# Index scores finished in PSUM, ties by one comparison, q rotated by GpSimd, and the scores of two heads in one stretch of matmuls

**Trace summary.** How to read it: one execution, slowest core, us unless ns; L and a number is a source line. 1 busy time by engine, 2 the same in 40 slices (tenths; PEclk the granted TensorE clock), 3 DMA queues, 4 the chain that set the end, 5 groups by cost and what they waited for, 6 DMA issues and landing times.

```text
span 228.7 us, 2794 instructions; the slowest of 8 cores (225.2 to 228.7 us)
## 1 busy us (share of the span) xinstructions
PE 201.8 (88%) x948; PEld 161.2 (70%) x948; DVE 150.6 (66%) x331; ACT 124.0 (54%) x208; POOL 125.0 (55%) x60
## 2 busy tenths in 40 slices
PE   7799999779999937999999996861999999998990
PEld 7588887567658816888888896851667787876970
DVE  1467304694979989961979988899105647676624
ACT  3576778854255062432756576721336859866431
POOL 1034000405928999138099993299858785994400
PEclk9889999999999995999999999996558999999999
DMA  5999999673158192460514894241422554765002
GB/s 114 310 307 334 339 333 308 234 227 62 37 184 266 43 310 62 62 214 1 92 35 153 315 294 136 94 171 47 139 93 90 171 177 146 245 185 186 0 0 92
DMA packets 13726, 37.77 MB, mean 165 GB/s; under 512 B 2176, under 2 KB 4608, under 8 KB 13712
## 3 DMA queue, kind: packets, MB, share of 16 engines
q1 hardware_dynamic: 13568, 37.34, 52.8%
q10 hardware_dynamic: 144, 0.26, 0.3%
HBM read 34.38 MB, written 0.52 MB: 153 GB/s over the span
## 4 chain that ended last, share of the span: by engine, by line
PE 42%; DVE 20%; ACT 11%; DMA 9%; SPq 8%; issue 7%; DVEq 0%; ACTq 0%
PE banks L517 12%; PE banks L518 10%; PE banks L519 10%; DMA wraw<-units 9%; ACT junk_low L869 4%; PE banks L731 3%; SPq L372 3%; PE banks L744 3%; DVE VP L1012 3%; SPq L354 2%; ACT junk_high L869 2%; DVE ge L1102 2%; DVE cand L1104 2%; PE banks L615 2%; DVE key L1055 1%
## 5 line engine op out<-in xcount | busy, mean ns | idle before, releaser
L454 POOL TENSOR_TENSOR wlo<-wraw,whi 128x1024 fp32r<-128x1024 f32 x26 | 68.4, 2647 | 60.3 <-ACT whi L776 50.2
L776 ACT ACTIVATE whi<-wraw 128x1024 fp32r<-128x1024 f32 x24 | 24.6, 1051 | 11.5 <-DMA wraw<-units 11.4
L517 PE MATMUL banks<-whi,xh 128*128 128x512 f32 x72 | 29.2, 405 | 0.0
L518 PE MATMUL banks<-wlo,xh 128*128 128x512 f32 x72 | 28.7, 399 | 0.0
L519 PE MATMUL banks<-whi,xl 128*128 128x512 f32 x72 | 28.6, 397 | 0.0
L517 PE MATMUL banks<-xh,whi 128*128 128x512 f32 x64 | 25.8, 404 | 1.6 <-DVE Kf L1001 1.3
L519 PE MATMUL banks<-xh,wlo 128*128 128x512 f32 x64 | 25.6, 401 | 0.0
L518 PE MATMUL banks<-xl,whi 128*128 128x512 f32 x64 | 25.6, 399 | 0.0
L869 ACT ACTIVATE junk_high<-key,cand 128x512 bf16<-128x512 int16 x16 | 11.5, 722 | 20.6 <-DVE cand L1104 11.6
L1153 DVE CUSTOM_DVE_ANT_0 Pr<-banks,bias 128x1024 f32<-128x1024 f32 x8 | 9.8, 1221 | 13.5 <-PE banks L731 8.3
L869 ACT ACTIVATE junk_low<-key,cand 128x512 bf16<-128x512 f32 x16 | 11.5, 722 | 9.8 <-DVE cand L1104 8.3
(11 more groups left out here) (200 smaller groups left out, 481.0 us busy)
## 6 DMA issues: line engine op xcount, KB each, us to landing
wraw<-units SPq DMA_DIRECT2D x30, 512.0 KB, 3.8
rows<-x_rows SPq DMA_DIRECT2D x8, 512.0 KB, 18.0
xraw<-xT SPq DMA_DIRECT2D x7, 512.0 KB, 10.7
more_raw<-units SPq DMA_DIRECT2D x5, 512.0 KB, 3.4
whi_raw<-units SPq DMA_DIRECT2D x4, 512.0 KB, 4.7
iqraw<-w_iq SPq DMA_DIRECT2D x2, 520.0 KB, 20.3
adm<-admit SPq DMA_DIRECT2D x2, 512.0 KB, 4.8
xg<-own_T SPq DMA_DIRECT2D x1, 520.0 KB, 4.7
```

The source lines that it names most:

```text
L454: g.tensor_tensor(unit_lo(n), unit_raw(n), unit_hi(n).bitcast(F32), ALU.subtract).then_inc(S["w_lo"], 1)
L517: mm(acc, lh, rh, start=first, stop=False)
L518: mm(acc, lh, rl_, start=False, stop=False)
L776: A(unit_hi(n), unit_raw(n), ACT.Copy).then_inc(S["v_w_hi"] if n in V_UNITS else S["w_hi"], 1)
```

**Starting point.**

- median of 3 runs: 234.85 us (232.13 to 235.49)
- the profiled execution's own time: 230.51 us
- its span, first to last instruction, slowest core: 228.7 us
- span of the other cores: 225.2 to 228.7 us
- PE busy / weight loads: 201.8 us (88%) / 161.2 us
- DVE, ACT, POOL busy: 150.6, 124.0, 125.0 us
- chain that ended last, by engine: PE 42%, DVE 20%, ACT 11%, DMA 9%

**Computes.**

```python
xn = rms_norm(x, norm_pre_g)
proj = xn @ w_in          # h, b, c, z_conv, q, k, v, z_attn, q_idx, k_idx, w_idx
y_conv = b * causal_conv3(c * h) * silu(z_conv)
q, k, q_idx, k_idx = rotary on the first 16 of every 64 dims
score[t,s] = sum over 4 index heads of w_idx[t,h] * relu(q_idx[t,h] . k_idx[s])
score = where(s < (t // 64 + 1) * 64, score, -inf)
sel = the 256 best keys of every query (lax.top_k: of equal scores the first)
o = softmax(q . k[sel] * 64 ** -0.5) @ v[sel]     # 8 heads of 64
y = concat(y_conv, o * silu(z_attn)) @ w_out
out = x + rms_norm(y, norm_post_g)
```

**Modification.**

- **Scores.** The relu writes back into the PSUM bank. DVE adds the heads from PSUM into `key`, the first one onto `adm`, which now holds 0 for admissible keys and -3.39e38 for others; the last head's sum goes back into PSUM, where it is scaled; sign mask and exclusive-or make `key`. This is done by halves of 512 keys. The low part of the index query gets 64 rows of zeros, so that both matmuls of a score have 128 rows. On ACT the rounding of unit 6 moves behind the index key.
- **Order of the logits.** Pieces 3 to 5 run ahead of the first unit of q, 6 and 7 right behind it.
- **q.** GpSimd rotates it, behind the split of unit 11. Its transposes move behind tiles 0 to 2 of v, and the small matmul, which waits for q's rest, from tile 3 to tile 4. Task Q moves from step 7 to step 20, B from 11 to 23, R from 5 and 6 to 7 and 8, V by 2 to 5 steps; V6 and V7 stand behind the last step.
- **Ties.** ACT computes `over` = 4096 x (key - cand), into space of x that is free once v is done; one comparison of `mC - need` with it replaces two operations. `hT` moves behind `bias`. POOL waits for `bias` ahead of unit 21.
- **v** is stored as all high parts, then all rests; its rest is one operation, and the output of a head is added up in rows 0 to 63 for every head.
- **Attention scores.** One S covers two heads: the matmuls of the even head (rows 0 to 63) and the odd head (rows 64 to 127) alternate, into banks 0, 1 and 5, 6. The tables of the three engines are written anew around this, and the convolution stands behind unit 31.

```diff
-DVE_STEPS = steps("""u m0 m1 m2 p0 ga r0 r1 m3 p1 o0 r2 r3 o1 m4 p2 gz m5 p3 r4 r5 o2 p4 o3 gb m6 p5 yq
+DVE_STEPS = steps("""u m0 m1 m2 p0 r0 ga r1 m3 p1 o0 r2 m4 p2 r3 o1 gz m5 p3 o2 r4 gb m6 p4 r5 o3 yq m7 p5 o4 r6 p6 o5 r7 p7 o6 o7""")
-CONV_AFTER = 27
+CONV_AFTER = 31
-TASKS = {3: ["P"], 5: ["R4", "R5"], 6: ["R6", "R7"], 7: ["Q"], 11: ["B"], 13: ["V0"], 14: ["V1"], 15: ["V2"], 17: ["V3"],
-         20: ["V4"], 23: ["V5"], 27: ["H20"], 30: ["V6"], 31: ["V7"]}
+TASKS = {3: ["P"], 7: ["R4", "R5"], 8: ["R6", "R7"], 17: ["V0"], 18: ["V1"], 19: ["V2"], 20: ["Q"], 22: ["V3"],
+         23: ["B"], 25: ["V4"], 27: ["V5"], 28: ["H20"], 32: ["V6", "V7"]}
...
+            pool.wait_ge(S["rope_loaded"], 32)
+            pool.wait_ge(S["iq_rope"], 6)
+            pool.wait_ge(S["q_ready"], 1)
+            rotate(pool, g, qs[:], HEADS, S["q_rope"])
...
+                if n == POOL_UNITS[1]:
+                    pool.wait_ge(S["bias_ready"], 1)
                 split_unit(n)
...
                 if j >= 3:
-                    pe.wait_ge(S["relu_ready"], j - 2)
+                    pe.wait_ge(S["key_step"], j - 2)
...
-                mm(pb[IDX_BANKS[j % 3]], qiL[0:HD, h, :], kiH[0:HD, cols], start=False, stop=True).then_inc(S["logit_psum"], 1)
+                mm(pb[IDX_BANKS[j % 3]], qiL[:, h, :], kiH[:, cols], start=False, stop=True).then_inc(S["logit_psum"], 1)
...
-                if j >= 2:
-                    act.wait_ge(S["key_step"], j - 1)
-                A(rl[:, j % 2, :], pb[IDX_BANKS[j % 3]], ACT.Relu, scale=IDX_SCALE).then_inc(S["relu_ready"], 1)
+                A(pb[IDX_BANKS[j % 3]], pb[IDX_BANKS[j % 3]], ACT.Relu, scale=IDX_SCALE).then_inc(S["relu_ready"], 1)
...
+                    for n in range(2):
+                        cols = slice(n * HALF, (n + 1) * HALF)
+                        for q, k, first, last in ((QTh, KH, True, False), (QTh, KL, False, False), (QTl, KH, False, True)):
+                            for half in range(2):
+                                r = HD * half
+                                i = mm(pb[5 * half + n], q[r:r + HD, a, :], k[r:r + HD, a, cols], start=first, stop=last)
...
+                    A(minus[:], cand[:], ACT.Copy, scale=-OVER).then_inc(S["over_step"], 1)
+                    act.wait_ge(S["over_step"], 1)
+                    act.wait_ge(S["v_psum"], TILES)
+                    A(over[:], key[:], ACT.Identity, bias=minus[:], scale=OVER).then_inc(S["over_ready"], 1)
...
-                for s in range(2):
-                    i = V.scalar_tensor_tensor(lo[:, :, s, :], v_psum(t)[:, :, s, :], rstd[:, t:t + 1], hi[:, :, s, :].bitcast(F32), ALU.mult, ALU.subtract)
-                i.then_inc(S["v_lo"], 1)
+                V.scalar_tensor_tensor(lo, v_psum(t), rstd[:, t:t + 1], hi.bitcast(F32), ALU.mult, ALU.subtract).then_inc(S["v_lo"], 1)
...
+            V.tensor_scalar(qiL[HD:P, :, :].rearrange(flat), ident[HD:P, 0:1].to_broadcast((HD, IH * P)), 0.0, None, ALU.mult).then_inc(S["qi_lo"], 1)
...
-            scale_h()
             dve.wait_ge(st, at + 2)
             V.tensor_scalar(need[:], mC[:, SEQ - 1:SEQ], below[:], 0.5, ALU.add, ALU.mult).then_inc(st, 1)
             dve.wait_ge(st, at + 3)
-            V.scalar_tensor_tensor(mE[:], mC[:], need[:], mE[:], ALU.is_le, ALU.mult).then_inc(st, 1)
+            dve.wait_ge(S["over_ready"], 1)
+            V.scalar_tensor_tensor(mE[:], mC[:], need[:], over[:], ALU.subtract, ALU.is_gt).then_inc(st, 1)
             dve.wait_ge(st, at + 4)
-
-            V.scalar_tensor_tensor(mE[:], key[:], cand[:], mE[:], ALU.is_le, ALU.subtract).then_inc(st, 1)
-            dve.wait_ge(st, at + 5)
```

More of the change, by code:

```diff
@@ L49 @@
 BIG = 3.0e38
-ADMIT, REFUSE = 3.4028235e38, -3.3895314e38
+REFUSE = -3.3895314e38
 EPS = 1e-6
@@ L57 @@
 RANK0 = 2.0 * TOPK
+OVER = 4.0 * SEQ
 WARM_UP = 11
@@ L244, in build @@
         yf, _, e = place("yf", [P, PAIRS, P], F32, e)
-        other, _, e = place("other", [P, 2, P], F32, e)
+        other, _, e = place("other", [P, 3, P], F32, e)
         yTh, _, e = place("yTh", [P, KB, P], F32R, e)
@@ L248, in build @@
         assert e <= x_end
+        over, _, _ = place("over", [P, SEQ], F32, o_Pr + 4 * SEQ)
         oS, _, e = place("oS", [P, DM], F32, o_Pr)
@@ L631, in _ @@
             k_second(3)
+            for j in range(3, 6):
+                logits(j)
             pe.wait_ge(S["rbc_ready"], 2)
             own_unit(Q_BLOCK, 0, 7)
-            for j in range(3, 6):
+            for j in range(6, len(LOGITS)):
                 logits(j)
             own_unit(Q_BLOCK, 1, 7)
-            for j in range(6, len(LOGITS)):
-                logits(j)
             own_unit(Q_BLOCK, 2, 7)
@@ L643, in _ @@
             k_second(KB - 1)
-            pe.wait_ge(S["q_rope"], 6)
-            for b in range(PAIRS):
-                i = nc.tensor.transpose(pb[7][:, b * P:(b + 1) * P], qs[:, b * P:(b + 1) * P], ident[:])
-            i.then_inc(S["qT_psum"], 1)
             def v_step(t, k):
@@ L676, in _ @@
                 if t == 3:
+                    pe.wait_ge(S["q_rope"], 6)
+                    for b in range(PAIRS):
+                        i = nc.tensor.transpose(pb[7][:, b * P:(b + 1) * P], qs[:, b * P:(b + 1) * P], ident[:])
+                    i.then_inc(S["qT_psum"], 1)
+                if t == 4:
                     pe.wait_ge(S["qT_lo"], 1)
@@ L914, in _ @@
                         act.wait_ge(S["o_summed"], a - 1)
-                    A(other[r:r + HD, 0, :], pb[4][o:o + HD, 0:P], ACT.Copy).then_inc(S["o_other"], 1)
+                    A(other[0:HD, a % 2, :], pb[4][HD:P, 0:P], ACT.Copy).then_inc(S["o_other"], 1)
                 if kind == "g":
@@ L1037, in _, with add_head @@
             KEY_STEP = S["key_step"]
-            for j, (h, n) in enumerate(LOGITS):
-                dst = key[:, n * HALF:(n + 1) * HALF]
+            half = [slice(n * HALF, (n + 1) * HALF) for n in range(2)]
+            def add_head(j):
+                h, n = LOGITS[j]
+                dst, logit = key[:, half[n]], pb[IDX_BANKS[j % 3]]
                 dve.wait_ge(S["relu_ready"], j + 1)
                 if h == 0:
-                    V.tensor_scalar(dst, rl[:, j % 2, :], wI[:, 0:1], None, ALU.mult).then_inc(KEY_STEP, 1)
+                    V.scalar_tensor_tensor(dst, logit, wI[:, 0:1], adm[:, half[n]], ALU.mult, ALU.add).then_inc(KEY_STEP, 1)
@@ new lines, in norm_key, with key_mask, flip_key @@
+            def norm_key(n):
+                V.tensor_tensor(key_psum[n], key_psum[n], rbc[:, half[n]], ALU.mult).then_inc(KEY_STEP, 1)
+            def key_mask(n):
+                V.tensor_scalar(kt[:, half[n]], key_psum[n].bitcast(I32), 31, 0x7fffffff, ALU.arith_shift_right, ALU.bitwise_and).then_inc(KEY_STEP, 1)
+            def flip_key(n):
+                V.tensor_tensor(key[:, half[n]].bitcast(I32), key_psum[n].bitcast(I32), kt[:, half[n]], ALU.bitwise_xor).then_inc(KEY_STEP, 1)
+            key_psum = [pb[IDX_BANKS[j % 3]] for j in (len(LOGITS) - 2, len(LOGITS) - 1)]
@@ L1050, in _ @@
+            dve.wait_ge(S["adm_loaded"], 16)
+            for j in range(len(LOGITS) - 1):
+                add_head(j)
+            dve.wait_ge(KEY_STEP, 7)
+            norm_key(0)
+            add_head(len(LOGITS) - 1)
+            dve.wait_ge(KEY_STEP, 8)
+            key_mask(0)
             dve.wait_ge(KEY_STEP, 9)
-            V.tensor_tensor(key[:], key[:], adm[:], ALU.min).then_inc(KEY_STEP, 1)
+            norm_key(1)
             dve.wait_ge(KEY_STEP, 10)
-            V.tensor_scalar(kt[:], key[:].bitcast(I32), 31, 0x7fffffff, ALU.arith_shift_right, ALU.bitwise_and).then_inc(KEY_STEP, 1)
+            flip_key(0)
```

97 lines of the change are left out of this document (43 added, 54 removed).

**Predicted.** PE, the busiest engine, was taken to wait for a serial DVE and ACT chain; 151.5 to S0, 55.5 for the loop and 5.65 for the end gave a 212.7 us span, and 217 was predicted between 214.5 and 218.9, range 211 to 225.

**After the run.** Faster: a run takes 6.4% less time than it did.

The changed kernel takes 218.41 us (median of 4 runs, 218.02 to 224.36) beside 233.73 (232.13 to 235.49) for the kernel before: ratio 0.936, interval 0.9265 to 0.9455. 217 was forecast, within 211 to 225.

The account below looks back on a forecast made before the run.

Parts of the forecast that it names:

- first count: Start of the search on DVE, after the index scores: at 71.0 us against 81.99 before, a gain of 11 us.
- q's rest ready: End of task Q at search step 20, which PE needs for tile 4 of v: at 111.3 us.
- S0: First attention scores on PE, behind W1 and W2: begin at 151.5 us, with `u` delaying PE only 0.9 us.
- The scores: Index scores: 128 rows everywhere save 3.0 us over 16 matmuls; DVE's seven operations from PSUM take 4.8 us.
- A new wait at tile 4: PE, ahead of tile 4 of v, stands still 9 us for q's rest, with 2.8 us for the clock behind it.
- q on POOL: q's rotation, six operations of 0.22 to 1.05 us each, done by 94.3 at the latest, ahead of PE at 96.1.
- The pairs: Attention scores of two heads overlap at 0.114 us per matmul: 7.1 us in all, twelve matmuls in 1.6 us.
- rival one: Attention scores: the two heads' matmuls don't overlap, 0.2275 us each, 5.5 us more, 222.5 us; chance 0.22.
- The rival in which alternation drains: Attention scores: alternating costs more than it saves; at 0.42 us per matmul 231.7 us, with lower clock 252; chance 0.04.
- The per-head loop: From the first attention scores to the last matmul: PE's work 51.0 us plus some 4 of waits, 55.5 against 59.65.
- the waits of my own walk: PE's waits in the per-head loop, all behind W5: T5 0.9, O4 1.5, F0 1.2, F7 0.9, some 4 us.
- `bias` with POOL held: Mask ahead of the attention scores: two operations at 1.2 us, ready at 145.4; at 3.3 each, 149.6, before W2's end.

Follow-up runs that it names:

- Q at 16: Changed kernel with q's split (task Q) ahead of search step 16 instead of 20: median 208.93 us, 0.9011 of the kernel before.
- at 22: Changed kernel with q's split (task Q) at search step 22 instead of 20: median 219.97 us, 0.9506 of the kernel before.
- on one half: Changed kernel with both heads of a pair computed from rows 0 to 63: median 222.99 us, 0.9637 of the kernel before.
- the second profile of the changed kernel: The changed kernel itself, unedited, run again beside the experiments: median 217.78 us, 0.9364 of the kernel before.

**Why the prediction was right, and where a size was off.**

| step | forecast | measured |
|---|---|---|
| first score | 56.9 | 56.70 |
| first count | 71.0 | 70.18 |
| q's last unit copied | 77.7 | 77.53 |
| PE at tile 4 | 102.2 | 101.78 |
| q's rest ready | 111.3 | 110.16 |
| `bias` ready | 145.4 | 144.95 |
| S0 | 151.5 | 151.83 |
| S0 to the last matmul | 55.5 | 58.70 |
| end | 5.65 | 6.0 |
| span | 212.7 | 216.5 |

- **The scores**: right in size and cause. Sums out of PSUM take 0.70 to 0.76 us, as the earlier trace rows had it, and the two experiments on them price the halves of the step: PSUM in place of SBUF 6.4 us at the first count, 128 rows in place of 64 2.6 (3.0 forecast). From the first score to the first count it is 13.5 us in place of 24.7; the two make 9.0 of these 11.2 if they simply add. The rest (scaling, mask and exclusive-or in PSUM, the order of the pieces) was not tested apart, and neither were the ties, the layout of v and the tables of the loop.
- **A new wait at tile 4**: right, 8.4 for 9. Q at 16 and at 22 show that it counts nearly one to one, and that this wait was the largest thing that the change left.
- **q on POOL**: 0.31 to 0.33 us an operation lies near the lower bound of 0.22, and POOL was done at 87.93, 7.8 us ahead of PE. That it cost nothing was right; that it saved 4.1 us of DVE's time was not in the working.
- **The pairs**: the price was right (12 in 1.59 to the next unit, 1.6 forecast; 3.0 on one half, so rival one falls). The reason was half right: two halves of the rows do work side by side, but by themselves, whether the heads alternate or stand in threes. The rival in which alternation drains falls too, at 1.59. By the Trainium skill ("TensorEngine Tiling (Array Packing)", Key Properties) tiles work in parallel; the trace agrees, at 0.23 us for two matmuls of 512 columns on two halves.
- **The per-head loop is the term that was mis-sized**: 58.70 for 55.5, and nearly all of it is the clock, which I had priced behind the wait at tile 4, from the earlier trace rows, and nowhere in the loop. It comes from two sources; a stretch's length times what is missing to 1.00 estimates each. Around F0 it is 4.7 x 0.36 = 1.7: the waits of my own walk, 1.2 for T5, 1.4 for O4 and 0.8 for F0, stand right ahead of it. The core that is read falls to 0.50 at this place in every profile behind the change; cores 2 and 4 of this execution don't, behind waits of the same length. The other source is S0 and the first units, 5.3 x 0.19 = 1.0, and up to 175 us 17.9 x 0.06 = 1.1; by starts that are 0.26 apart in place of 0.23 it is nearer 1.4 than 2.1. This is the clock of 0.81 of the last section. It stands behind no wait, and nothing in the rows of before announced it. Without either, core 4 of the same execution took 55.9 from S0 to the last matmul. So the walk itself held: the waits of T5, O4, F0 and F7 are 1.2, 1.4, 0.8 and 0.7 (0.9, 1.5, 1.2 and 0.9 forecast).
- **That 217 came within 1.5 us of 218.41 is partly luck.** The working gives a span of 212.7, which is 214.5 for the profiled execution; that took 218.32. I had gone up 2.5 us to 217 because the median before lay 4.3 above its profiled execution. After the change the two fall together, and the allowance filled what the loop lacked. By spans the gain is 12.2 us where 16 were forecast, by medians 15.3.
- **`bias` with POOL held**: the duration was right (1.23, and 3.26 with POOL), and so was that W2 hides it either way.

**What to carry to other kernels.**

A wait of the busiest engine is to be priced with the clock that can follow it: 1.9 us ahead of W2 cost 1.7 more, 8.6 ahead of tile 4 some 2.4, the three short ones ahead of the stretch around F0 1.7. It doesn't always follow: behind the 0.8 us ahead of S0 the second profile of the changed kernel stays at 1.00. Find the task whose lateness counts one to one and move that before anything else: three table entries (Q, V6, V7) gave 12 us more (217.78 to 205.80), where the whole change gave 15. Two products over 64 rows cost as much as one when they stand on different halves of the rows, write different banks as here, and are written close to each other; strict alternation isn't needed, turns of three do, and six in a row are too many (2.2 us a pair in place of 1.6). A sum over two tensors in SBUF should be priced with GpSimd at work beside it, and one operand left in PSUM where there is a choice.

**What the runs showed of the hardware that was not expected.**

- **A clock between the levels.** In the first profile of the changed kernel the granted clock of core 6 is 0.81 from 148 to 162 us, between the levels of 1.2 and 2.4 GHz, and it isn't a mix: matmuls of 512 columns start 0.26 us apart throughout, where at 1.00 it is 0.23. The last row is core 4 in the second of the two stretches at S0.

```profile
154.01 0.43 PE L540 MATMUL banks<-more_lo,xo 128*128 128x512 f32 x1
154.27 0.43 PE L541 MATMUL banks<-more_hi,xo 128*128 128x512 f32 x1
...
153.60:157.10 3.50, 3.50 (x20) 2.48 (x16) 2.38 (x4) 1.45 (x3) 1.43 (x1) 1.00 0.74 261
```

  The Trainium skill ("TensorE: Matmul & The Clock Gate", Part 1) knows such a third state, 13/16 of the clock, and lays it to a peak-current limit that takes a whole die and stays while dense matmuls last. The 0.81 agrees with it. The rest doesn't: the cores have it in pairs and at different times, 0 and 1 from 139 to 145, 4 and 5 from 133 to 147, 6 and 7 from 123 to 137 and again from 148 to 162, while PE works on. No run here shows the cause.
- **Two matmuls at once out of order.** A matmul whose half of the rows is free began ahead of up to three that are written before it. The description of the search says that an engine does its instructions strictly in the order written; for PE's matmuls these runs show otherwise. Nothing in the trace of before, where heads stood apart, had shown that.
- **DVE waits for GpSimd's split, but not for all of its rounding.** With q on DVE, an operation of 0.22 us that started 0.03 us behind a split of POOL ended 0.08 us behind that split's end (81.33 and 81.25). By the Trainium skill ("SBUF — State Buffer", SBUF: two separate sides) an operation with two inputs in SBUF waits until GpSimd's ends; the trace agrees for the split. For what followed it doesn't: POOL's rounding ran from 81.22 to 83.99, and DVE's operation from 81.26 was done in 1.08, the two behind it in 0.22 each. The trace of before has the same beside the rounding from 86.86 to 89.63: 1.08 from 86.90, then 0.22. No run shows why.
